# Turning V and the attention probabilities on VectorE in 32x32 blocks instead of on TensorE, with each product with V issued one panel later

## The chip, the core and the metric

The kernel runs on one core of a Trainium2 chip. The core has TensorE (PE in the profile, its weight loads PEld), VectorE (DVE), ScalarE (ACT), GpSimd (POOL) and SyncE (SP), each with its own instruction stream; they meet only at semaphores. Matrix products go from SBUF into the eight banks of PSUM; DMA queues move data between HBM and SBUF. The metric is the device time of one execution in microseconds (us), median of several runs.

## The reference

One layer of a streaming encoder, one step, for 320 tokens (64 sample tokens, then 256 prompt tokens) with a model width of 2048:

```python
n = rmsnorm(h); u = n @ w_in      # columns: qA kA vA qB kB vB forget gateA gateB
oa = band attention, mixer A, 8 heads x 128, with a bias by relative distance
ob = forgetting attention, mixer B, 8 heads x 128, with decay F[t] - F[s]
m = sigmoid(ga) * (oa @ w_a_proj) + sigmoid(gb) * (ob @ w_b_proj);  h += m @ w_o
h += relu(rmsnorm(h) @ w_up)**2 @ w_down
h += (p @ w_ple_proj) * sigmoid(rmsnorm(h) @ w_ple_gate);  y = rmsnorm(h)
```

In every head the probabilities are a softmax over the keys, and the output is probs @ V. Keys, values and forget values are outputs as well. All of it is float32.

## The kernel before

Activations lie feature-major: 16 blocks of 128 features by 320 tokens. A weight matrix is read as panels of 128 output columns; a panel is two slabs of 128x1024 floats (512 KB each), and there are four slots for slabs in SBUF. Each product is made from three single-pass products of rounded parts (hi*hi, hi*lo, lo*hi): SP loads a slab into `w_raw`, ACT copies it rounded into `w_hi` (L622), DVE subtracts to get `w_lo` (L942), and PE runs 24 matmuls of 320 columns on the slab (L389 to L391 in `multiply`), 48 on a panel. Before each half of a panel PE waits for the slab's `w_lo` (semaphore `s_wlo`, a count, so slabs are finished in their order). ACT may overwrite a slot's `w_hi` when PE has finished the slab four before.

The attention is made of 16 units (8 heads by the mixers A and B), and three panels (q, k, v of the next unit) stand beside each. Unit by unit, `evacuate` on DVE takes each panel's sum out of PSUM. Written by hand, the order around unit u is this:

- PE: a panel, then `scores(u)` (three fp32 products and three 128x128 transposes of V through the identity), a second panel, half of the third, `turn(u)` (five transposes of the probabilities), the other half, and `attend(u)` (five fp32 products with V).
- DVE: q out of PSUM, half a panel's split, `logits(u)` (scores plus bias, row maxima), the other half's split, `invert(u)` (reciprocal of the row sums), k out of PSUM, two splits, v out of PSUM, a split, `split_output(u)` (low part of the unit's output, L998), a split.
- ACT: two copies of slabs, `load_unit` (five DMA issues for the next unit), `store_kv` (two DMA issues), a copy of the turned V from PSUM (L680), the three exponentials, three slabs, a copy of the turned probabilities (L693), a slab, `split_output(u)` (high part of the output, L698).
- POOL: `normalise(u)` scales the probabilities by the inverse sums (L1308), then the next bias.

Each engine takes its instructions in the order written; there is no scheduler. `load_unit` waits for the product with V of the unit whose buffers it overwrites. Panels are numbered from T_UNIT = 0; the units take panels 0 to 47, and T_MERGE = 48 starts the gate and merge panels. The first unit and the last are written out apart.

Of the kernel before, what the change touches and what calls it, by code (L numbers as in the profile page):

```python
# [24 lines left out]
P = 128  # L25
D_MODEL = 2048
HEADS = 8
# [91 lines left out]
def hybrid_layer(nc, io):  # L119
    from contextlib import ExitStack  # L120

    with ExitStack() as ctx:
# [63 lines left out]
        o_acc = banks[:, SAMPLE, S1:S1 + TOK]  # L186
# [82 lines left out]
        s_vcopy = sem("value_rows_ready")  # L269
        s_turn = sem("probs_turned")  # L270
        s_tcopy = sem("turned_probs_ready")
# [90 lines left out]
        def _(pe):  # L362
# [36 lines left out]
            def scores(u):  # L399
# [12 lines left out]
                nc.tensor.matmul(banks[:, SAMPLE, S0:S1], q[:, 0:P], k[:, 0:S1], start=True, stop=True)  # L412
                for j in range(3):
                    tr = nc.tensor.transpose(banks[:, VALUES, j * HD:(j + 1) * HD], v[:, j * P:(j + 1) * P], ident[:, :])  # L414
                tr.then_inc(s_score, 1)

            def turn(u):

                pe.wait_ge(s_prob, u.count(3, 3))

                after(pe, s_tcopy, u.count())
                b = banks[:, TURNED, :]

                nc.tensor.transpose(b[:, 0:P], probs[:, 0:P], ident[:, :])
                nc.tensor.transpose(b[:, NEW:NEW + P], probs[:, NEW:NEW + P], ident[:, :])
                nc.tensor.transpose(b[:, P:2 * P], probs[:, P0:P1], ident[:, :])
                nc.tensor.transpose(b[:, 2 * P:3 * P], probs[:, P1:P1 + P], ident[:, :])
                nc.tensor.transpose(b[:, 3 * P:4 * P], probs[:, P1 + P:P2], ident[:, :]).then_inc(s_turn, 1)
# [28 lines left out]
            def merge(t, first=False):  # L457
                multiply(t, o_hi, o_lo, s_olo if first else None, UNITS, second=2 + t.half)
# [40 lines left out]
            unit(Panel(T_UNIT + 3), Unit(0, 0))  # L499
            with pe.Fori(1, HEADS) as i:  # L500
                t = Panel(T_UNIT, 6, i)
                unit(t, Unit(i - 1, 1))
                unit(t.plus(3), Unit(i, 0))
# [111 lines left out]
        def _(act):  # L615
# [60 lines left out]
            def exps(u):  # L676

                act.wait_ge(s_score, u.count(1, 1))
                after(act, s_pv, u.count())
                nc.scalar.activation(v_rows[:, :], banks[:, VALUES, 0:3 * HD], ACT.Copy).then_inc(s_vcopy, 1)  # L680

# [6 lines left out]

            def copy_turned(u):

                act.wait_ge(s_turn, u.count(1, 1))
                after(act, s_pv, u.count())
                nc.scalar.activation(probs_t[:, :], banks[:, TURNED, :], ACT.Copy).then_inc(s_tcopy, 1)  # L693
# [76 lines left out]
            split_weights(Panel(7), (0,))  # L770
            copy_turned(Unit(0, 0))
# [18 lines left out]
            with act.Fori(1, HEADS) as i:  # L790
                t = Panel(T_UNIT, 6, i)
                unit(t, Unit(i - 1, 1), Unit(i, 0))
                unit(t.plus(3), Unit(i, 0), Unit(i, 1))
# [21 lines left out]
            split_weights(t.plus(2), (0,))  # L815
            store_kv(last)
# [3 lines left out]
            split_weights(t.plus(3), (0,))  # L820
            copy_turned(last)
            split_weights(t.plus(3), (1,))
# [113 lines left out]
        def _(dve):  # L936
# [37 lines left out]
            def logits(u):  # L974
# [4 lines left out]
                after(dve, s_turn, u.count())  # L979
# [82 lines left out]
            nc.vector.memset(probs[NEW:P, S0:S1], 0.0).then_inc(s_zero, 1)  # L1062
# [40 lines left out]
            split_weights(Panel(7), (0,))  # L1103
            split_output(Unit(0, 0))
# [334 lines left out]
```

## Time and profile before

| what | value |
|---|---|
| median of 3 runs (lowest to highest) | 1896.57 us (1896.57 to 1896.69) |
| the profiled execution's own time | 1896.45 us |
| its span in the trace, first to last instruction | 1894.6 us |
| granted TensorE clock, mean | 0.998 |
| busy: PE, DVE, ACT, POOL | 1885.0, 893.6, 725.6, 193.1 us |

The span is 1.85 us shorter than the execution's own time. Times inside the trace are counted from the span's start. A busy PE means that one of its pipelined matmuls is in flight; the time from the start of one matmul to the start of the next tells what one costs in the stream.

### The profile page before, as it was taken

Reading aid. Unit: us, or ns where it says so; the run is one execution under the profiler, and the core shown is the slowest. Engines: PE = TensorE matmul, PEld = TensorE weight load, DVE = VectorE, ACT = ScalarE, POOL = GpSimd, SP = SyncE. Lnnn points to the kernel's source line nnn. Section 1 sums busy time; section 2 is a strip of 40 time slices with the busy share of each in tenths; the row PEclk is TensorE's granted clock in tenths of the full one; section 3 lists DMA queues with packets and bytes.
Section 4 is the critical chain, followed back from the end, with each engine's and each line's share of the span. In section 5 each row is a group of like instructions: output and inputs, shape, how many; then the busy total and the mean of one; then the engine's idle time right before and its main releaser. Section 6 shows DMA issues by size and latency. Waiting matters only on the chain.

```text
span 1894.6 us, 34999 instructions
## 1 busy us (share of the span) xinstructions
PE 1885.0 (99%) x12883; PEld 1881.2 (99%) x12883; DVE 893.6 (47%) x1122; ACT 725.6 (38%) x907; POOL 193.1 (10%) x280
## 2 busy tenths in 40 slices
PE   9999999999999999999999999999999999999998
PEld 9999999999999999999999999999999999999998
DVE  8544444444444444555443344434443444555554
ACT  6334444343333333334333333323332333333564
POOL 0111111120000000220000011000100000122121
PEclk9999999999999999999999999999999999999999
DMA  7544444446444444444444444444444444444443
GB/s 263 171 156 162 162 161 162 163 144 213 143 155 136 159 147 145 144 154 159 142 158 147 146 144 153 155 155 133 155 149 157 145 147 147 143 153 153 155 136 100
DMA packets 95043, 292.38 MB, mean 154 GB/s; under 512 B 13168, under 2 KB 26632, under 8 KB 94856
## 3 DMA queue, kind: packets, MB, share of 16 engines
q1 hardware_dynamic: 76496, 275.32, 44.5%
q10 hardware_dynamic: 18520, 16.69, 2.8%
q8 instruction: 18, 0.29, 0.1%
q14 instruction: 9, 0.07, 0.0%
HBM read 284.08 MB, written 9.46 MB: 155 GB/s over the span
## 4 chain that ended last, share of the span: by engine, by line
PE 99%; DVE 0%; DMA 0%; ACT 0%; issue 0%; SPq 0%; ACTq 0%
PE banks L390 31%; PE banks L391 31%; PE banks L389 31%; PE banks L465 0%; PE banks L466 0%; PE banks L467 0%; PE banks L411 0%; PE banks L414 0%; PE banks L412 0%; PE banks L563 0%; PE banks L562 0%; PE banks L561 0%; DMA h<-in_x_t 0%; PE banks L440 0%; PE banks L583 0%; PE banks L439 0%
## 5 line engine op out<-in xcount | busy, mean ns | idle before, releaser
L622 ACT ACTIVATE w_hi<-w_raw 128x1024 fp32r<-128x1024 f32 x510 | 539.1, 1060 | 996.9 <-PE banks L391 988.5
L389 PE MATMUL banks<-x_hi,w_hi 128*128 128x320 f32 x2512 | 780.6, 311 | 0.0
L391 PE MATMUL banks<-x_hi,w_lo 128*128 128x320 f32 x2512 | 776.2, 309 | 0.0
L390 PE MATMUL banks<-x_lo,w_hi 128*128 128x320 f32 x2512 | 776.2, 309 | 0.0
L942 DVE TENSOR_TENSOR w_lo<-w_raw,w_hi 128x1024 fp32r<-128x1024 f32 x510 | 604.2, 1220 | 22.9 <-ACT w_hi L622 22.8
L390 PEld LDWEIGHTS banks<-x_lo,w_hi 128*128 128x128 f32 x2512 | 471.7, 188 | 0.2
L389 PEld LDWEIGHTS banks<-x_hi,w_hi 128*128 128x128 f32 x2512 | 471.7, 188 | 0.2
L391 PEld LDWEIGHTS banks<-x_hi,w_lo 128*128 128x128 f32 x2512 | 471.5, 188 | 0.0
L389 PE MATMUL banks<-o_hi,w_hi 128*128 128x320 f32 x1280 | 395.6, 309 | 0.0
L391 PE MATMUL banks<-o_hi,w_lo 128*128 128x320 f32 x1280 | 395.6, 309 | 0.0
L390 PE MATMUL banks<-o_lo,w_hi 128*128 128x320 f32 x1280 | 395.6, 309 | 0.0
L389 PEld LDWEIGHTS banks<-o_hi,w_hi 128*128 128x128 f32 x1280 | 240.2, 188 | 0.0
L390 PEld LDWEIGHTS banks<-o_lo,w_hi 128*128 128x128 f32 x1280 | 240.2, 188 | 0.0
L391 PEld LDWEIGHTS banks<-o_hi,w_lo 128*128 128x128 f32 x1280 | 240.2, 188 | 0.0
L1169 DVE TENSOR_TENSOR h<-banks,h 128x320 f32 x80 | 39.3, 492 | 263.5 <-PE banks L391 263.5
L1343 POOL TENSOR_TENSOR tmp<-tmp 128x320 f32<-128x320 f32 x64 | 46.1, 721 | 741.6 <-DVE tmp L1183 741.6
L1183 DVE SCALAR_TENSOR_TENSOR tmp<-banks,rstd 128x320 f32<-128x320 f32 x64 | 31.4, 491 | 137.9 <-PE banks L391 137.9
L1332 POOL TENSOR_TENSOR sq<-h 128x320 f32 x47 | 33.9, 720 | 584.8 <-DVE h L1169 504.3
L1126 DVE TENSOR_TENSOR tmp<-banks,rstd 128x320 f32<-128x320 f32 x47 | 23.1, 491 | 127.4 <-PE banks L391 127.4
L1187 DVE TENSOR_TENSOR o_lo<-tmp,o_hi 128x320 f32 (+1 forms) x64 | 31.5, 492 | 104.5 <-ACT o_hi L854 103.2
L390 PE MATMUL banks<-m_lo,w_hi 128*128 128x320 f32 x256 | 79.1, 309 | 0.0
L391 PE MATMUL banks<-m_hi,w_lo 128*128 128x320 f32 x256 | 79.1, 309 | 0.0
(159 smaller groups left out, 1049.6 us busy)
## 6 DMA issues: line engine op xcount, KB each, us to landing
w_raw<-in_w_slabs SPq DMA_DIRECT2D x515, 512.0 KB, 4.1
out_kv_t<-k_t ACTq DMA_DIRECT2D x16, 160.0 KB, 3.6
out_kv_t<-v_t ACTq DMA_DIRECT2D x16, 160.0 KB, 4.3
h<-in_x_t ACTq DMA_DIRECT2D x1, 2560.0 KB, 10.2
out_y<-y_rows SPq DMA_DIRECT2D x8, 256.0 KB, 3.0
h<-in_x_t SPq DMA_DIRECT2D x3, 640.0 KB, 9.1
f_keys<-f_rows ACTq DMA_DIRECT2D x8, 224.0 KB, 3.1
bias_rows<-in_rel_rows ACTq DMA_DIRECT2D x1, 1024.0 KB
```

The costliest lines, as they stand in the source:

```text
L389: nc.tensor.matmul(out, w_hi[:, slot, ws], hi[:, xs], start=k == lo_k, stop=False)
L390: nc.tensor.matmul(out, w_hi[:, slot, ws], lo[:, xs], start=False, stop=False)
L391: mm = nc.tensor.matmul(out, w_lo[:, slot, ws], hi[:, xs], start=False, stop=k == hi_k)
L622: nc.scalar.activation(w_hi[:, slot, :], w_raw[:, slot, :], ACT.Copy).then_inc(s_whi, 1)
L942: nc.vector.tensor_tensor(w_lo[:, slot, :], w_raw[:, slot, :], f32(w_hi[:, slot, :]), ALU.subtract).then_inc(s_wlo, 1)
L1126: nc.vector.tensor_tensor(tm(dst), summed(t, base), rstd[:, :], ALU.mult).then_inc(s_acc, 1)
L1169: nc.vector.tensor_tensor(blk(h, n), summed(t), blk(h, n), ALU.add).then_inc(s_acc, 1)
L1183: nc.vector.scalar_tensor_tensor(out=tm(0), in0=acc, scalar=0.0, in1=rstd[:, :], op0=ALU.max, op1=ALU.mult).then_inc(s_acc, 1)
L1187: nc.vector.tensor_tensor(blk(o_lo, n), tm(1), f32(blk(o_hi, n)), ALU.subtract).then_inc(s_olo, 1)
L1332: nc.gpsimd.tensor_tensor(sq[:, :], blk(h, n), blk(h, n), ALU.mult).then_inc(s_sq, 1)
L1343: nc.gpsimd.tensor_tensor(tm(1), tm(0), tm(0), ALU.mult).then_inc(s_sqr, 1)
```

## The change

The eight TensorE transposes of a unit are gone, and with them the two ACT copies out of PSUM. On DVE, `turn_values` turns V with 16 instructions and `turn_probs` the probabilities with 24; each reads 32 partitions and writes 32 others, three (or two) blocks of 32x32 at a time, from SBUF to SBUF. `attend` of a unit now stands after the first panel of the next unit, just before that unit's `scores`; its accumulator moves to the PSUM bank that held the turned V. `split_output` on ACT and DVE moves with it: on ACT it stands behind the next unit's `load_unit`, on DVE in front of the next unit's `logits`. At the end, the last unit's product stands between the two halves of the first merge panel.

```diff
 def scores(u):                                     # PE
-                after(pe, s_olo, u.count())
-                after(pe, s_vcopy, u.count())
...
-                for j in range(3):
-                    tr = nc.tensor.transpose(banks[:, VALUES, j * HD:(j + 1) * HD], v[:, j * P:(j + 1) * P], ident[:, :])
-                tr.then_inc(s_score, 1)
-            def turn(u):
...
             def attend(u):
-                pe.wait_ge(s_tcopy, u.count(1, 1))
-                pe.wait_ge(s_vcopy, u.count(1, 1))
-                pe.wait_ge(s_logit, u.count(2, 2))
+                pe.wait_ge(s_turned, u.count(1, 1))
+                pe.wait_ge(s_vrows, u.count(1, 1))
+                after(pe, s_olo, u.count())
-            def unit(t, before):
+            def unit(t, earlier, before):
                 mix_in(t)
-                if before:
-                    scores(before)
+                if earlier:
+                    attend(earlier)
+                scores(before)
                 mix_in(t.plus(1))
-                mix_in(t.plus(2), between=(lambda: turn(before)) if before else None)
-                if before:
-                    attend(before)
+                mix_in(t.plus(2))
...
-            mix_in(Panel(T_MERGE), between=lambda: scores(last))
-            mix_in(Panel(T_MERGE + 1), between=lambda: turn(last))
-            attend(last)
-            merge(Panel(T_MERGE + 2), first=True)
+            def last_scores():
+                attend(Unit(HEADS - 1, 0))
+                scores(last)
+            mix_in(Panel(T_MERGE), between=last_scores)
+            mix_in(Panel(T_MERGE + 1))
+            merge(Panel(T_MERGE + 2), first=True, between=lambda: attend(last))
 # ACT
-            def unit(t, before, this):
+            def unit(t, earlier, before, this):
                 split_weights(t.plus(2))
                 load_unit(this)
+                split_output(earlier)
                 store_kv(before)
                 exps(before)
                 split_weights(t.plus(3))
-                split_weights(t.plus(4), (0,))
-                copy_turned(before)
-                split_weights(t.plus(4), (1,))
-                split_output(before)
+                split_weights(t.plus(4))
 # DVE
+            def by_block(t, first, count, stride, at):
+                return t[:, first:first + count * stride].rearrange("p (n c) -> p n c", n=count)[:, :, at:at + 32]
+            def turn_values(u):
+                after(dve, s_pv, u.count())
+                dve.wait_ge(s_acc, u.count(3, T_UNIT + 3))
+                for i in range(4):
+                    for j in range(4):
+                        src = by_block(v_t[u.mixer][32 * i:32 * i + 32], 0, 3, P, 32 * j)
+                        tr = nc.vector.transpose(by_block(v_rows[32 * j:32 * j + 32], 0, 3, P, 32 * i), src)
+                tr.then_inc(s_vrows, 1)
+            def turn_probs(u):
+                dve.wait_ge(s_prob, u.count(3, 3))
+                after(dve, s_pv, u.count())
+                for i in range(4):
+                    for j in range(4):
+                        src = by_block(probs[32 * i:32 * i + 32], P0, 3, P, 32 * j)
+                        nc.vector.transpose(by_block(probs_t[32 * j:32 * j + 32], P, 3, P, 32 * i), src)
+                for i in range(NEW // 32):
+                    for j in range(4):
+                        src = by_block(probs[32 * i:32 * i + 32, 32 * j:32 * j + P], 0, 2, NEW, 0)
+                        tr = nc.vector.transpose(by_block(probs_t[32 * j:32 * j + 32], 0, 2, NEW, 32 * i), src)
+                tr.then_inc(s_turned, 1)
...
-            split_weights(Panel(7), (0,))
-            split_output(Unit(0, 0))
-            split_weights(Panel(7), (1,))
+            turn_values(Unit(0, 0))
+            turn_probs(Unit(0, 0))
+            split_weights(Panel(7))
-            def unit(t, before, this):
+            def unit(t, earlier, before, this):
                 evacuate(t, this, 0)
                 split_weights(t.plus(2), (0,))
+                split_output(earlier)
                 logits(before)
                 split_weights(t.plus(2), (1,))
                 invert(before)
+                turn_values(before)
                 evacuate(t.plus(1), this, 1)
-                split_weights(t.plus(3))
+                split_weights(t.plus(3), (0,))
+                turn_probs(before)
+                split_weights(t.plus(3), (1,))
                 evacuate(t.plus(2), this, 2)
-                split_weights(t.plus(4), (0,))
-                split_output(before)
-                split_weights(t.plus(4), (1,))
+                split_weights(t.plus(4))
...
             last = Unit(HEADS - 1, 1)
             t = Panel(T_MERGE)
-            split_weights(t.plus(2), (0,))
+            split_output(Unit(HEADS - 1, 0))
             logits(last)
+            turn_values(last)
             invert(last)
             gate_logits(t, 0)
-            split_weights(t.plus(2), (1,))
+            split_weights(t.plus(2))
+            turn_probs(last)
             gate_logits(t.plus(1), 2)
             split_weights(t.plus(3))
             split_output(last)
```

The first place is DVE in the loop over heads, behind the reciprocal of the row sums (`inv_sum`), down to the last split of the unit. Before:

```order
L992 RECIPROCAL inv_sum<-exp_sum 128x3 [waits probs_ready,exp_ready]
L972 TENSOR_TENSOR k_t<-banks,rstd 128x320 [waits kv_stored1,scores_ready,slab_multiplied]
L941 REGISTER_ALU
L942 TENSOR_TENSOR w_lo<-w_raw,w_hi 128x1024 [waits slab_hi_ready]
L941 REGISTER_ALU
L942 TENSOR_TENSOR w_lo<-w_raw,w_hi 128x1024 [waits slab_hi_ready]
L972 TENSOR_TENSOR v_t<-banks,rstd 128x320 [waits kv_stored1,scores_ready,slab_multiplied]
L941 REGISTER_ALU
L942 TENSOR_TENSOR w_lo<-w_raw,w_hi 128x1024 [waits slab_hi_ready]
L998 ISA [waits o_hi_ready]
L998 TENSOR_TENSOR o_lo<-banks,o_hi 128x320
```

The same place in the changed kernel (its own line numbers: L913 is the split, L943 takes k and v out of PSUM, L982 to L996 are the block transposes):

```order
L963 RECIPROCAL inv_sum<-exp_sum 128x3 [waits probs_ready,exp_ready]
L982 STREAM_TRANSPOSE v_rows<-v_t 32x3x32 [waits acc_read,attended]
L982 STREAM_TRANSPOSE v_rows<-v_t 32x3x32 x15
L943 TENSOR_TENSOR k_t<-banks,rstd 128x320 [waits kv_stored1,scores_ready,slab_multiplied]
L912 REGISTER_ALU
L913 TENSOR_TENSOR w_lo<-w_raw,w_hi 128x1024 [waits slab_hi_ready]
L992 STREAM_TRANSPOSE probs_t<-probs 32x3x32 [waits attended,probs_ready]
L992 STREAM_TRANSPOSE probs_t<-probs 32x3x32 x15
L996 STREAM_TRANSPOSE probs_t<-probs 32x2x32 x8
L912 REGISTER_ALU
L913 TENSOR_TENSOR w_lo<-w_raw,w_hi 128x1024 [waits slab_hi_ready]
L943 TENSOR_TENSOR v_t<-banks,rstd 128x320 [waits kv_stored1,scores_ready,slab_multiplied]
```

Sixteen block transposes stand in front of the way out for k, and 24 between the two splits that before followed each other; the low part of the output has left this place.

The second place is ACT in the same loop, at the start of a unit whose next unit is of mixer A: the DMA issues of `load_unit` and what follows them. Before (L680 is the copy of the turned V):

```order
L666 DMA v_cache<-in_v_cache 128x128
L671 ISA
L674 ISA [waits acc_read]
L674 DMA out_kv_t<-k_t 128x320
L674 ISA
L674 DMA out_kv_t<-v_t 128x320
L678 REGISTER_ALU
L680 ACTIVATE v_rows<-banks 128x384 [waits attended,scores_ready]
```

In the changed kernel (L638 to L652 are the five issues of `load_unit`, L674 is the high part of the output of the unit before last, L660 the stores):

```order
L638 ISA [waits attended,logits_ready]
L638 DMA bias<-bias_rows 128x192
L639 ISA
L639 DMA bias<-bias_rows 128x128
L640 DMA bias<-bias_rows 128x256
L651 ISA
L651 DMA k_t<-in_k_cache_t 128x128
L652 DMA v_cache<-in_v_cache 128x128
L313 ISA
L674 ISA [waits attended]
L674 ACTIVATE o_hi<-banks 128x320
L657 ISA
```

The high part of the output now stands behind the five issues, and those wait for a product with V (`attended`) that PE runs only at this point of the unit; before, that product lay a panel further back.

## Rows read from the trace of the kernel before

**Rows 1.** The page, busy time, share of the span and instructions of two engines.

```profile
PE 1885.0 (99%) x12883; PEld 1881.2 (99%) x12883; DVE 893.6 (47%) x1122; ACT 725.6 (38%) x907; POOL 193.1 (10%) x280
```

**Rows 2.** Windows, one unit's period: busy us and count of each engine, clock, DMA.

```profile
113.57:137.66 24.09, 24.09 (x171) 24.01 (x170) 10.43 (x16) 8.96 (x15) 2.42 (x5) 1.00 0.51 162
```

**Rows 3.** Timeline of PE in that unit: start us, length us, line, operation, count.

```profile
113.57 0.38 PE L410 MATMUL banks<-k_t,q_t 128*128 128x128 f32 x2
...
114.55 0.49 PE L414 MATMUL banks<-ident,v_t 128*128 128x128 f32 x3
...
125.44 0.27 PE L424 MATMUL banks<-ident,probs 128*128 128x128 f32 x1
...
125.87 0.27 PE L428 MATMUL banks<-ident,probs 128*128 128x128 f32 x1
...
129.50 0.33 PE L438 MATMUL banks<-probs_t,v_cache 128*128 128x64 f32 x2
...
130.76 0.30 PE L390 MATMUL banks<-x_lo,w_hi 128*128 128x320 f32 x1
```

**Rows 4.** Timeline of DVE in the same unit; in brackets idle time before and releaser.

```profile
113.87 0.49 DVE L967 SCALAR_TENSOR_TENSOR q_t<-banks,rstd 128x320 f32<-128x320 f32 x1 [4.75 <-PE banks L391]
114.28 1.22 DVE L942 TENSOR_TENSOR w_lo<-w_raw,w_hi 128x1024 fp32r<-128x1024 f32 x1
115.41 0.55 DVE L980 TENSOR_TENSOR probs<-banks,bias 128x384 f32<-128x384 f32 x1
115.88 0.34 DVE L981 TENSOR_TENSOR probs<-banks,bias 64x192 f32<-64x192 f32 x1
116.14 0.85 DVE L986 TENSOR_REDUCE neg_max<-probs 128x1 f32<-128x128 f32 x3
116.92 1.21 DVE L942 TENSOR_TENSOR w_lo<-w_raw,w_hi 128x1024 fp32r<-128x1024 f32 x1
119.77 0.18 DVE L992 RECIPROCAL inv_sum<-exp_sum 128x3 f32<-128x3 f32 x1 [1.65 <-ACT probs L686]
```

**Rows 5.** Timeline of ACT and its queue in the same unit.

```profile
114.12 0.37 ACTq L652 DMA_DIRECT2D bias<-bias_rows  x1
...
116.76 0.38 ACTq L674 DMA_DIRECT2D out_kv_t<-k_t  x1
...
118.24 0.39 ACT L686 ACTIVATE probs<-probs,neg_max 128x128 f32<-128x128 f32 x1
...
131.00 0.44 ACT L698 ACTIVATE o_hi<-banks 128x320 f32 x1 [0.24 <-PE banks L442]
```

**Rows 6.** Timeline of ACT's queue in a unit that loads for mixer B.

```profile
89.97 0.36 ACTq L658 DMA_DIRECT2D f_keys<-f_rows  x1
...
93.21 0.36 ACTq L674 DMA_DIRECT2D out_kv_t<-k_t  x1
```

**Rows 7.** Timeline of POOL in the unit of rows 3.

```profile
120.17 2.24 POOL L1308 TENSOR_SCALAR probs<-probs,inv_sum 128x128 f32<-128x128 f32 x3 [17.19 <-DVE inv_sum L992]
```

**Rows 8.** Groups by line and shape, DVE: busy us, mean ns | idle before.

```profile
L1011 DVE TENSOR_TENSOR wf<-wf_raw,wf 128x128 fp32r<-128x128 f32 x1 | 0.3, 293 | 3.0 <-ACT wf L711 3.0
```

**Rows 9.** Timeline of DVE around the one memset on partitions 64 to 127.

```profile
34.94 0.22 DVE L1062 MEMSET probs<- 64x192 f32 x1
35.19 0.49 DVE L967 SCALAR_TENSOR_TENSOR q_t<-banks,rstd 128x320 f32<-128x320 f32 x1
35.60 0.48 DVE L972 TENSOR_TENSOR k_t<-banks,rstd 128x320 f32<-128x320 f32 x1
```

**Rows 10.** Timeline of DVE, v of panel 5 out of PSUM.

```profile
57.45 0.49 DVE L972 TENSOR_TENSOR v_t<-banks,rstd 128x320 f32<-128x320 f32 x1 [2.35 <-PE banks L391]
```

**Rows 11.** Windows near the end of the program; columns as in rows 2.

```profile
1883.00:1884.00 1.00, 0.12 (x2) 0.11 (x2) 0.96 (x3) 0.97 (x3) 0.00 (x0) 0.97 0.00 0
1884.00:1885.00 1.00, 1.00 (x6) 1.00 (x6) 0.97 (x2) 0.97 (x2) 0.00 (x0) 0.50 0.29 109
1885.00:1886.00 1.00, 1.00 (x6) 1.00 (x6) 0.97 (x2) 0.95 (x3) 0.00 (x0) 0.50 1.04 385
```

More of the change, by code:

```diff
@@ L407, in scores @@
                 after(pe, s_logit, u.count(2))
-                after(pe, s_olo, u.count())
-                after(pe, s_vcopy, u.count())
                 nc.tensor.matmul(banks[:, SCORES, 0:P], q[:, NEW:NEW + P], k[:, S1:S1 + P], start=True, stop=True)
                 nc.tensor.matmul(banks[:, SCORES, P:P + SEQ], q[:, NEW + P:TOK], k[:, S1:KEYS], start=True, stop=True)
-                nc.tensor.matmul(banks[:, SAMPLE, S0:S1], q[:, 0:P], k[:, 0:S1], start=True, stop=True)
-                for j in range(3):
-                    tr = nc.tensor.transpose(banks[:, VALUES, j * HD:(j + 1) * HD], v[:, j * P:(j + 1) * P], ident[:, :])
-                tr.then_inc(s_score, 1)
-            def turn(u):
[L419 to L428, printed above, removed]
+                nc.tensor.matmul(banks[:, SAMPLE, S0:S1], q[:, 0:P], k[:, 0:S1], start=True, stop=True).then_inc(s_score, 1)
             def attend(u):
-                pe.wait_ge(s_tcopy, u.count(1, 1))
-                pe.wait_ge(s_vcopy, u.count(1, 1))
-                pe.wait_ge(s_logit, u.count(2, 2))
+                pe.wait_ge(s_turned, u.count(1, 1))
+                pe.wait_ge(s_vrows, u.count(1, 1))
+                after(pe, s_olo, u.count())
                 vc = v_cache[u.mixer]
@@ L445, in mix_in, with merge @@
                 multiply(t, x_hi, x_lo, between=between, bank_read=bank_read)
-            def unit(t, before):
+            def unit(t, earlier, before):
                 mix_in(t)
-                if before:
-                    scores(before)
+                if earlier:
+                    attend(earlier)
+                scores(before)
                 mix_in(t.plus(1))
-                mix_in(t.plus(2), between=(lambda: turn(before)) if before else None)
-                if before:
-                    attend(before)
-            def merge(t, first=False):
-                multiply(t, o_hi, o_lo, s_olo if first else None, UNITS, second=2 + t.half)
+                mix_in(t.plus(2))
+            def merge(t, first=False, between=None):
+                multiply(t, o_hi, o_lo, s_olo if first else None, UNITS, second=2 + t.half, between=between)
             def head_step(t, k, slot):
@@ L498, in _ @@
                         token_sums(0, 1)
-            unit(Panel(T_UNIT + 3), Unit(0, 0))
-            with pe.Fori(1, HEADS) as i:
+            unit(Panel(T_UNIT + 3), None, Unit(0, 0))
+            unit(Panel(T_UNIT + 6), Unit(0, 0), Unit(0, 1))
+            unit(Panel(T_UNIT + 9), Unit(0, 1), Unit(1, 0))
+            with pe.Fori(2, HEADS) as i:
                 t = Panel(T_UNIT, 6, i)
-                unit(t, Unit(i - 1, 1))
-                unit(t.plus(3), Unit(i, 0))
+                unit(t, Unit(i - 1, 0), Unit(i - 1, 1))
+                unit(t.plus(3), Unit(i - 1, 1), Unit(i, 0))
             last = Unit(HEADS - 1, 1)
-            mix_in(Panel(T_MERGE), between=lambda: scores(last))
-            mix_in(Panel(T_MERGE + 1), between=lambda: turn(last))
-            attend(last)
-            merge(Panel(T_MERGE + 2), first=True)
+            def last_scores():
[4 more added lines that the diff above has]
+            merge(Panel(T_MERGE + 2), first=True, between=lambda: attend(last))
             mix_in(Panel(T_MERGE + 3))
@@ L784, in unit @@
                 split_weights(t.plus(3))
-                split_weights(t.plus(4), (0,))
-                copy_turned(before)
-                split_weights(t.plus(4), (1,))
-                split_output(before)
-            with act.Fori(1, HEADS) as i:
+                split_weights(t.plus(4))
+            unit(Panel(T_UNIT + 6), Unit(0, 0), Unit(0, 1), Unit(1, 0))
+            unit(Panel(T_UNIT + 9), Unit(0, 1), Unit(1, 0), Unit(1, 1))
+            with act.Fori(2, HEADS) as i:
                 t = Panel(T_UNIT, 6, i)
-                unit(t, Unit(i - 1, 1), Unit(i, 0))
-                unit(t.plus(3), Unit(i, 0), Unit(i, 1))
+                unit(t, Unit(i - 1, 0), Unit(i - 1, 1), Unit(i, 0))
+                unit(t.plus(3), Unit(i - 1, 1), Unit(i, 0), Unit(i, 1))
             def sigmoid(t, src, dst):
@@ L819, in _ @@
             sigmoid(t, 0, 1)
-            split_weights(t.plus(3), (0,))
-            copy_turned(last)
-            split_weights(t.plus(3), (1,))
+            split_weights(t.plus(3))
             sigmoid(t.plus(1), 2, 3)
@@ L978, in logits @@
                 dve.wait_ge(s_bias[m], u.head * (2 + m) + (2 + m))
-                after(dve, s_turn, u.count())
+                after(dve, s_turned, u.count())
                 nc.vector.tensor_tensor(probs[:, P0:P2], banks[:, SCORES, 0:P2 - P0], bias[m][:, P0:P2], ALU.add).then_inc(s_logit, 1)
@@ L1112, in unit @@
                 invert(before)
+                turn_values(before)
                 evacuate(t.plus(1), this, 1)
[L1114 removed]
+                split_weights(t.plus(3), (0,))
+                turn_probs(before)
+                split_weights(t.plus(3), (1,))
                 evacuate(t.plus(2), this, 2)
[L1116 to L1120 removed]
+                split_weights(t.plus(4))
+            unit(Panel(T_UNIT + 6), Unit(0, 0), Unit(0, 1), Unit(1, 0))
+            unit(Panel(T_UNIT + 9), Unit(0, 1), Unit(1, 0), Unit(1, 1))
+            with dve.Fori(2, HEADS) as i:
                 t = Panel(T_UNIT, 6, i)
[L1122 to L1123 removed]
+                unit(t, Unit(i - 1, 0), Unit(i - 1, 1), Unit(i, 0))
+                unit(t.plus(3), Unit(i - 1, 1), Unit(i, 0), Unit(i, 1))
             def gate_logits(t, dst, base=0):
```

25 lines of the change are left out of this document (6 added, 19 removed).

## The prediction

> **What bounds the kernel now.** I read the page first: PE is busy for 1885.0 of 1894.6 us, DVE for 893.6 [rows 1]. A busy PE could still hide waits, so I took the windows of one unit next, from one `scores` to the next: 24.09 us, all of it PE, at full granted clock, while DVE works 10.43 us of it [rows 2]. Then the timelines of the four engines in that unit. On PE each start follows the one before without a gap; DVE and ACT mostly wait for PE (4.75 us before the q row [rows 4]). So whatever PE no longer does is gained, as long as the splits of the weights still arrive before PE asks for them. That second half is where this change is decided.
>
> **What PE loses.** The five transposes of the probabilities start 0.1075 us apart (125.44 to 125.87, four steps [rows 3]). The three of V end 0.49 us after the first starts and one lasts 0.27 alone, so they stand 0.11 apart [rows 3]. Eight at 0.109 are 0.87 us a unit, and sixteen units give 13.9 us. The parts of a unit add up: `scores` without V takes 0.98 (113.57 to 114.55), V 0.33, the probabilities 0.54, `attend` 1.11 (129.50 to 130.76, less one weight matmul of 0.147); 24.09 less these 2.96 leaves 7.04 for a panel and 3.52 for a half, and 7.04 over 48 matmuls is that 0.147. Putting `attend` next to `scores` costs or gives nothing I can see: its matmuls and those of `scores` follow one another at their own rates on both sides now. I bound it by one matmul's 0.15 us either way, 2.4 us in all, and take nothing.
>
> **What ACT loses.** Its two copies from PSUM go. ACT waits for PE anyway, so this gives nothing by itself.
>
> **What DVE gains, and its price.** 40 instructions a unit: 32 on 96 columns, 8 on 64. No row shows a block transpose. Two bounds come from rows:
>
> - Streaming. 64x192 logits start 0.26 us before the next instruction (115.88 to 116.14 [rows 4]). A 128x1024 split lasts 1.22 [rows 4] and a 128x128 subtraction 0.293 [rows 8], so a column costs 0.927/896 = 1.035 ns. Then 0.26 is 0.06 and 192 columns. A transpose of 96 columns would take 0.16, of 64 columns 0.127, and all 40 take 6.1 us.
> - One after another. The subtraction's 0.293 is 0.16 and 128 columns, so 96 columns last 0.26 and 64 last 0.226 from start to end. If each waits for the one before to end, add a gap: the memset on partitions 64 to 127 starts at 34.94 and lasts 0.22, and the next instruction, back on partition 0, starts at 35.19, that is 0.03 after its end [rows 9]. Between 35.19 and 35.60 stand 0.41 us for an instruction that lasts 0.49: those two overlap by 0.08. So 0.29 and 0.257, and 40 take 9.28 + 2.06 = 11.34 us. If a column cost twice as much (no row excludes it), 0.39 and 0.32 would make 15.0.
>
> I take 11.34, because that memset writes another group of partitions than its neighbours, and it was not overlapped [rows 9]. Here each transpose writes another group of 32 partitions than the one before.
>
> The Trainium skill speaks to this in "VectorE: DVE Perf Modes", section "Two Vector instructions with no wait between them": an instruction whose input or output begins in another quadrant of 32 partitions than the last one's starts only when all earlier Vector instructions have finished. By that rule all 40 run one after another; the memset agrees [rows 9], a single case. The section "The three transpose paths" of the same page gives 311 ns for a 128x128 bf16 turn on VectorE; less 32 columns and with the gap that would be an estimated 0.31 us each, T = 12.1 instead of 11.34, and the sum below 42 instead of 30.
>
> **Where that time falls.** Zero is the end of a unit's first panel. PE then runs `attend` (1.11) and `scores` (0.98), two panels, and half of the next unit's first: at 2.09 + 14.08 + 3.52 = 19.69 it needs the split of that panel's second half. On DVE:
>
> - 0.30 q starts (113.57 to 113.87), 0.71 first split, to 1.84 [rows 4].
> - `split_output` of the unit before last is now in front of `logits`. Its product ends at 1.11; today ACT's copy starts 0.39 after that (130.76 less 0.147, to 131.00 [rows 3, 5]). But `load_unit` waits for the same product and stands in front: five issues take 2.64 us (114.12 to 116.76 [rows 5]), 3.24 for mixer B [rows 6]. So the copy starts at 1.5 + 2.64 = 4.14, lasts 0.44, and DVE, idle since 1.84, runs `o_lo` from 4.6 to 5.0. This is a wait the change adds; behind it stand `logits` and all below.
> - `logits` 1.51 (115.41 to 116.92), to 6.5; a split 1.13, to 7.65. The exponentials start when the first maximum is there, 0.73 + 0.27 after `logits` began, at 6.0 (two store issues, 1.09 us, are over by 5.4), and take 1.53 to the reciprocal (118.24 to 119.77 [rows 4, 5]): 7.55, hidden by the split. The reciprocal ends at 7.8.
> - 16 transposes of V, 4.64, to 12.4. POOL's scaling starts 0.4 after the reciprocal and takes 2.24 [rows 7]: 10.3, early enough. k out of PSUM, 0.45, and a split, 1.13: 14.05.
> - 24 transposes of the probabilities, 6.70, to 20.75; the split, 1.22, ends at 21.97.
>
> PE waits 21.97 - 19.69 = 2.3 us, 2.9 in units that load for mixer B, 2.6 on average. In general the wait is T - 9.05 and T - 8.45. After it DVE needs 2.7 us more, to 24.7, and the next unit begins at 23.2 + 2.3 = 25.5, so nothing piles up. The split is not the slab's only follower: SP reloads the slot behind it, but ACT needs that slab a panel and more later, so I cost it at nothing.
>
> The loop and the unit before it hold 14 such units. In 13 the wait is 2.6: 33.8 us. The edges:
>
> - First unit: both turns stand between v of panel 5 [rows 10] and panel 7's splits. They end 0.71 + 11.34 = 12.05 after panel 5, and PE wants them after panel 6, at 7.04: 5.0 us.
> - The 14th: `attend` and `scores` stand between the halves of the first gate panel, so it is `attend` that waits, for the turns' end at 21.3 (mixer B's loads): 1.6 us.
> - Last unit: DVE is free 3.9 us after that `attend` starts; o_lo, `logits`, V, one gate, two splits and 6.70 of turns end at 19.9. PE asks at 3.52 + 7.04 + 3.52 + 2.09 = 16.2: 3.7 us.
>
> Sum: -13.9 + 33.8 + 5.0 + 1.6 + 3.7 = +30.2. Against the profiled execution's own 1896.45 us that makes 1926.7; the median is 0.12 above it, which changes nothing. I say 1926.
>
> From T down, about 16 waits shrink together: the sum is 30.2 - 16 x (11.34 - T), and crosses zero at T = 9.45, that is 0.24 us an instruction.
>
> **Rivals.**
>
> 1. *The transposes stream* (T = 6.1). Then the split that PE wants at 19.69 ends at 10.6 + 6.1 = 16.7, and the first unit's turns at 6.8, before 7.04. No wait is left and the 13.9 us are gained: 1882.5. For it: the DVE instructions that follow one another without a wait overlap [rows 4]. Against it: the memset [rows 9]. It decides for any T below about 8.5; between 9.2 and 9.7 the change comes out within 3.8 us, 0.2%, which is about what this kernel's measurement can tell from no change.
> 2. *The waits also cost the clock.* Near the end PE is busy for 0.12 us of 1883 to 1884, and from 1884 on the granted clock is 0.50, the lower level (1.2 GHz), in two whole windows [rows 11]. If each of about 16 waits of 2.6 us brings as much, at least the 1 us of work lost in two such windows and perhaps 2, the sum rises by 16 to 32: about 1950. For it: a gap under 1 us went before that drop. Against: the stretch before it ran one-column products and transposes, here it is full panels.
> 3. *A column costs double.* T = 15.0: 30.2 + 16 x 3.66 = 89, 1985. Only the lack of a row speaks for it.
> 4. *ACT's late copy weighs less.* If `o_lo` waited only for its product, DVE would be 2.6 us ahead and the waits near zero: -13.9 + about 9 of edges, 1891. The order of the instructions speaks against it: the copy stands behind the issues.
>
> **How the numbers follow.** Forecast, transposes one after another at 0.27 to 0.31 us: 0.53, and its own range is 1911 (T = 10.4) to 1940 (T = 12.1). Clock as well: 0.12. Double columns: 0.04. Streaming: 0.23. Rival 4: 0.03. Between, within 0.2%: 0.05. Faster is 0.23 + 0.03 = 0.26, slower 0.53 + 0.12 + 0.04 = 0.69, same 0.05. To leave out no more than 2 in 10, the range must hold the streaming case below and most of the clock case above: 1882 to 1950.
>
> **What would show it.** Right: block transposes 0.26 us or more from start to start; DVE idle in front of `o_lo` for about 2.7 us, released by ACT; PE idle in each unit in front of its `L388` matmuls, released by a split on DVE, about 2.6 us; no transposes through the identity in the units. Wrong: starts 0.16 apart and a PE without gaps (rival 1), a granted clock under 1 in the units' windows (rival 2), or a wait of PE for anything but a split or the turned probabilities.

## The result, and the profile after

The changed kernel takes 1942.69 us (median of four runs, 1941.35 to 1944.22) against 1896.57 before: 46.1 us more, a ratio of 1.0245 (95% interval 1.0232 to 1.0258). It is slower, for the reason that the prediction gave and for one more that stood among its rivals. The page's busy times, the chain by engine, and the weights' first matmul with the idle time ahead of it and who ended it:

```profile
PE 1892.7 (98%) x12755; PEld 1884.6 (97%) x12755; DVE 1055.4 (54%) x1761; ACT 704.7 (36%) x869; POOL 181.1 (9%) x280
PE 86%; DVE 9%; issue 2%; ACTq 1%; ACT 1%; DMA 0%; POOL 0%; DVEq 0%; SPq 0%; POOLq 0%
L388 PE MATMUL banks<-x_hi,w_hi 128*128 128x320 f32 x2512 | 787.0, 313 | 27.0 <-DVE w_lo L913 27.0
```

PE has 128 instructions fewer, the 16 x 8 transposes, and DVE 639 more [rows 1]: 16 x 40 turns, less a memset that the change drops. DVE's 54% looks harmless, yet it now holds 9% of the chain that ended last. The waits of PE that lie in the units (waited us, times, the longest):

```profile
PE banks L388 <- DVE w_lo L913: 27.0, 13, 2.7
PE banks L419 <- DVE probs_t L996: 9.9, 3, 4.5
```

`L388` is the first of the three products with a weight slab, `L913` DVE's split, `L419` the first matmul of `attend`, `L996` the last series of turns. Thirteen units wait for the split, three edges for the turned probabilities. The new instructions by shape on DVE (busy us, mean ns):

```profile
L992 DVE STREAM_TRANSPOSE probs_t<-probs 32x96 f32<-32x96 f32 x256 | 68.9, 269 | 4.8 <-POOL probs L1313 1.6
L982 DVE STREAM_TRANSPOSE v_rows<-v_t 32x96 f32<-32x96 f32 x256 | 68.6, 268 | 3.2
L996 DVE STREAM_TRANSPOSE probs_t<-probs 32x64 f32<-32x64 f32 x128 | 30.1, 235 | 1.8
```

One unit on DVE, from the end of a first panel (120.77 on PE) on; it answers to [rows 4]:

```profile
121.08 0.49 DVE L938 SCALAR_TENSOR_TENSOR q_t<-banks,rstd 128x320 f32<-128x320 f32 x1 [1.31 <-PE banks L390]
...
126.35 0.49 DVE L969 TENSOR_TENSOR o_lo<-banks,o_hi 128x320 f32 x1 [3.65 <-ACT o_hi L674]
...
129.48 4.49 DVE L982 STREAM_TRANSPOSE v_rows<-v_t 32x96 f32<-32x96 f32 x16
...
135.53 4.51 DVE L992 STREAM_TRANSPOSE probs_t<-probs 32x96 f32<-32x96 f32 x16
140.06 1.97 DVE L996 STREAM_TRANSPOSE probs_t<-probs 32x64 f32<-32x64 f32 x8
142.06 1.23 DVE L913 TENSOR_TENSOR w_lo<-w_raw,w_hi 128x1024 fp32r<-128x1024 f32 x1
```

The three series take 4.49 + 4.51 + 1.97 = 10.97 us, 0.28 and 0.25 from start to start. The idle 3.65 ahead of `o_lo` is ACT's, whose queue shows, in the same unit, a long issue and then the copy that came behind all five:

```profile
123.84 1.13 ACTq L651 DMA_DIRECT2D k_t<-in_k_cache_t  x1
...
125.75 0.44 ACT L674 ACTIVATE o_hi<-banks 128x320 f32 x1 [3.72 <-issue]
```

PE is stopped until the split that begins at 142.06 ends. This is PE in that unit and in the next, and in the next also the granted clock (the last but two of the windows' columns):

```profile
143.34 0.41 PE L388 MATMUL banks<-x_hi,w_hi 128*128 128x320 f32 x1 [2.71 <-DVE w_lo L913]
143.59 0.31 PE L389 MATMUL banks<-x_lo,w_hi 128*128 128x320 f32 x1
...
146.96 0.33 PE L419 MATMUL banks<-probs_t,v_cache 128*128 128x64 f32 x2
```

```profile
169.30 0.64 PE L388 MATMUL banks<-x_hi,w_hi 128*128 128x320 f32 x1 [2.49 <-DVE w_lo L913]
169.74 0.47 PE L389 MATMUL banks<-x_lo,w_hi 128*128 128x320 f32 x1
170.00 0.47 PE L390 MATMUL banks<-x_hi,w_lo 128*128 128x320 f32 x1
...
174.37 0.33 PE L419 MATMUL banks<-probs_t,v_cache 128*128 128x64 f32 x2
```

```profile
168.00:169.00 1.00, 0.00 (x0) 0.00 (x0) 0.98 (x1) 0.00 (x0) 0.00 (x0) 1.00 0.00 0
170.00:171.00 1.00, 1.00 (x5) 1.00 (x5) 1.00 (x2) 0.00 (x0) 0.00 (x0) 0.50 0.40 90
171.00:172.00 1.00, 1.00 (x6) 1.00 (x5) 0.92 (x1) 0.00 (x0) 0.00 (x0) 0.50 0.99 389
173.00:174.00 1.00, 1.00 (x9) 1.00 (x8) 0.00 (x0) 0.00 (x0) 0.00 (x0) 1.00 1.00 381
```

After the first wait the matmuls follow at 0.147 us and the half panel takes 3.62 (143.34 to 146.96). After the second they are 0.267 apart until 172.4: the granted clock is 0.50, the lower level (1.2 GHz), and the same half panel takes 5.07. Nine units in a row look like the second (waits of 1.87 to 2.49; the other eight take 5.14 to 5.16), four like the first (1.26, 1.68, 2.71 and 1.88). So the length of one wait alone does not tell which it will be, and what does tell it stays open here. The first `attend` is an edge where the clock is low too:

```profile
68.27 0.69 PE L419 MATMUL banks<-probs_t,v_cache 128*128 128x64 f32 x2 [4.49 <-DVE probs_t L996]
...
72.76 0.47 PE L389 MATMUL banks<-x_lo,w_hi 128*128 128x320 f32 x1
```

The clock's mean over the span is 0.988; before it was 0.998.

The loss in parts, from the rows of the profiled execution (its span is 1939.5 against 1894.6, 44.9 more, of which 0.4 is left over):

| Part | us |
|---|---|
| eight transposes of 0.109, 16 units | -13.9 |
| PE's waits, 27.0 + 9.9 | +36.9 |
| each of the 16 waits is listed from the modelled end of the matmul before, 0.31 after its start, not 0.147 | +2.6 |
| the first matmul after a wait keeps the next for 0.25, not 0.147 | +1.6 |
| half clock in nine units, 46.3 - 9 x 3.62 | +13.7 |
| half clock at the first `attend` (4.49 to the second weights' matmul, 2.35 where the clock stays, in the experiment with added matmuls) and at the last (3.98 for it and eight matmuls, where 1.22 + 0.1 + 8 x 0.147 = 2.5 are due) | +3.6 |
| sum | +44.5 |

### The profile page after: what moved, and what is told of

The parts are those of the page before. It is cut to its first block, busy times and chain, and to the rows that moved or that the text cites. A ratio compares the mean times of both kernels' runs of the same rounds, so it can differ in the third digit from the quotient of the medians.

```text
span 1939.5 us, 35204 instructions
## 1 busy us (share of the span) xinstructions
PE 1892.7 (98%) x12755; PEld 1884.6 (97%) x12755; DVE 1055.4 (54%) x1761; ACT 704.7 (36%) x869; POOL 181.1 (9%) x280
## 4 chain that ended last, share of the span: by engine, by line
PE 86%; DVE 9%; issue 2%; ACTq 1%; ACT 1%; DMA 0%; POOL 0%; DVEq 0%; SPq 0%; POOLq 0%
PE banks L388 28%; PE banks L389 27%; PE banks L390 27%; DVE probs_t L992 3%; DVE v_rows L982 2%; DVE w_lo L913 2%; DVE probs_t L996 1%; PE banks L445 0%; PE banks L446 0%; PE banks L447 0%; DVE k_t L943 0%; DVE neg_max L957 0%; DVE probs L951 0%; ACTq L651 0%; DMA h<-in_x_t 0%
## 5 line engine op out<-in xcount | busy, mean ns | idle before, releaser
L388 PE MATMUL banks<-x_hi,w_hi 128*128 128x320 f32 x2512 | 787.0, 313 | 27.0 <-DVE w_lo L913 27.0
L913 DVE TENSOR_TENSOR w_lo<-w_raw,w_hi 128x1024 fp32r<-128x1024 f32 x510 | 602.5, 1218 | 20.8 <-ACT w_hi L608 20.3
L388 PEld LDWEIGHTS banks<-x_hi,w_hi 128*128 128x128 f32 x2512 | 477.3, 190 | 30.6 <-DVE w_lo L913 30.4
L389 PEld LDWEIGHTS banks<-x_lo,w_hi 128*128 128x128 f32 x2512 | 477.6, 190 | 0.2
L390 PEld LDWEIGHTS banks<-x_hi,w_lo 128*128 128x128 f32 x2512 | 477.2, 190 | 0.0
L388 PE MATMUL banks<-o_hi,w_hi 128*128 128x320 f32 x1280 | 396.0, 309 | 0.0
L388 PEld LDWEIGHTS banks<-o_hi,w_hi 128*128 128x128 f32 x1280 | 240.7, 188 | 0.0
L1348 POOL TENSOR_TENSOR tmp<-tmp 128x320 f32<-128x320 f32 x64 | 46.2, 722 | 741.6 <-DVE tmp L1188 741.6
L388 PE MATMUL banks<-m_hi,w_hi 128*128 128x320 f32 x256 | 79.1, 309 | 0.0
## 6 DMA issues: line engine op xcount, KB each, us to landing
h<-in_x_t ACTq DMA_DIRECT2D x1, 2560.0 KB, 10.3
```

The lines of the kernel that those rows point to most:

```text
L388: nc.tensor.matmul(out, w_hi[:, slot, ws], hi[:, xs], start=k == lo_k, stop=False)
L389: nc.tensor.matmul(out, w_hi[:, slot, ws], lo[:, xs], start=False, stop=False)
L390: mm = nc.tensor.matmul(out, w_lo[:, slot, ws], hi[:, xs], start=False, stop=k == hi_k)
L913: nc.vector.tensor_tensor(w_lo[:, slot, :], w_raw[:, slot, :], f32(w_hi[:, slot, :]), ALU.subtract).then_inc(s_wlo, 1)
L1348: nc.gpsimd.tensor_tensor(tm(1), tm(0), tm(0), ALU.mult).then_inc(s_sqr, 1)
```

## The experiments

**Nearly no turns.** Theory: the small turns on DVE are the whole loss; the order of the work and what ACT and PE were spared cost nothing.

```diff
-                for i in range(4):
-                    for j in range(4):
+                for i in (3,):          # V: one of 16
+                    for j in (3,):
...                                      # the 24 of the probabilities: one; both tiles are zeroed once
```

> The changed kernel with all but one block transpose of V and one of the probabilities left out in each unit (the output of the attention is then not the reference's); everything else, the new place of the product with V included, stays. Theory (the 11 us of transposes on DVE make a split late, PE waits for it, and the clock falls after the wait): no wait of PE for a split in the units, clock 1.0, and the full gain of the eight TensorE transposes, 13.9 us: 1882 to 1885 us. Rival (the new place of the product, or ACT's new order, is what costs): PE still waits and the time stays above 1930 us.

1882.16 us, a ratio of 0.9927 (0.9911 to 0.9944), 14.1 us faster than before (1896.3, measured beside it); the interval leaves 3 us either way. No unit waits, and the clock is 0.999. So the -13.9 agrees with what is measured, and the new order by itself costs nothing that can be seen.

**Turns within one group of partitions.** Each block is read from the group of 32 partitions that it is written to (in the changed kernel that holds for one block in four), the count and the shapes stay.

```diff
-                for i in range(4):
-                    for j in range(4):
-                        src = by_block(v_t[u.mixer][32 * i:32 * i + 32], 0, 3, P, 32 * j)
+                for j in range(4):
+                    for i in range(4):
+                        src = by_block(v_t[u.mixer][32 * j:32 * j + 32], 0, 3, P, 32 * i)
...                                      # the probabilities likewise
```

> The changed kernel with the same 40 block transposes per unit, but each reads the group of 32 partitions that it writes, and four (or two) in a row stay in one group (so blocks land in other places than the reference needs). Theory (a transpose waits for the one before only where the group of partitions changes): starts 0.16 us apart inside a group and 0.28 where it changes, 40 in about 7.6 us instead of 11.0, below the 8.5 at which PE's waits end: 1883 to 1890 us. Rival (a block transpose takes 0.28 us whatever the groups): 11 us a unit again and 1942 us.

1883.59 us, 0.9934 (0.9917 to 0.9951). The series on DVE, from two units:

```profile
119.87 3.02 DVE L982 STREAM_TRANSPOSE v_rows<-v_t 32x96 f32<-32x96 f32 x16
100.90 3.04 DVE L992 STREAM_TRANSPOSE probs_t<-probs 32x96 f32<-32x96 f32 x16
103.96 1.50 DVE L996 STREAM_TRANSPOSE probs_t<-probs 32x64 f32<-32x64 f32 x8
```

The same 40 instructions take 7.56 us, not 10.97, and PE waits once in all units, 1.1 us ahead of an `attend`. The loss hangs on how long the turns keep DVE, and between 7.56 and 10.97 lies the point where PE begins to wait, where the prediction has it (8.5, and break-even at 9.45); no run narrows it further.

**What makes a small instruction wait for the one before it.** The kernel before, with seven series of six instructions at its end (the calls in short: where each writes, what it reads).

```diff
+ to(one, 0, n),         of(one, ..)          # transposes, one group
+ to(four[n % 4], 1, n), of(one, ..)          # another destination group each time
+ to(one, 2, n),         of(four[n % 4], ..)  # another source group each time
+ to(four[n % 4], 3, n), of(four[n % 4], ..)  # both change together
+ to(every, 4, n),       of(every, ..)        # all 128 partitions
+ to(one, 5, n),         ...                  # a sum of two tensors, one group
+ to(four[n % 4], 6, n), ...                  # the same, another destination group
```

> The kernel before with seven series of six small VectorE instructions at its end, 32 partitions x 96 elements each, each series on a source line of its own; none of them waits for anything. Read is the spacing, (length of the series less one duration) over 5. Series: transposes whose source and destination stay in the same group of 32 partitions; only the destination's group changes at each; only the source's group changes; both change together; transposes over all 128 partitions; a sum of two tensors with all in one group; the same sum with the destination's group changing. Theory (an instruction that writes another group of 32 partitions than the one before it waits for the end of that one): 0.19 without a change, 0.28 where the destination changes, for the sums too (their level may be another), 0.19 where only the source changes. Rival 1 (the crossing from one group to another costs): 0.28 in the second and third series, 0.19 in the first and fourth. Rival 2 (a change on either side costs): 0.28 in the second, third and fourth. Time: at most 12 us above before, not read.

It ran once, in 1898.94 us; read are the spacings. In that order (start, length of the series):

```profile
1887.33 1.06 DVE L1288 STREAM_TRANSPOSE w_raw<-tmp 32x96 f32<-32x96 f32 x6
1888.33 1.64 DVE L1290 STREAM_TRANSPOSE w_raw<-tmp 32x96 f32<-32x96 f32 x6
1889.98 1.67 DVE L1292 STREAM_TRANSPOSE w_raw<-tmp 32x96 f32<-32x96 f32 x6
1891.66 1.68 DVE L1294 STREAM_TRANSPOSE w_raw<-tmp 32x96 f32<-32x96 f32 x6
1893.35 1.08 DVE L1296 STREAM_TRANSPOSE w_raw<-tmp 128x96 f32<-128x96 f32 x6
1894.35 1.05 DVE L1298 TENSOR_TENSOR w_raw<-tmp 32x96 f32<-32x96 f32 x6
1895.33 1.55 DVE L1300 TENSOR_TENSOR w_raw<-tmp 32x96 f32<-32x96 f32 x6
```

From one series' start to the next's, over six: 0.167, 0.275, 0.280, 0.282, 0.167 and 0.163; the last, by its length less 0.247 for one over five, 0.261. My theory, that only the destination's group matters, falls: a new source group costs the same. So does the first rival, that the crossing itself costs: the fourth series never crosses. The second rival holds, a change on either side. A sum of two tensors behaves like a transpose where the destination's group changes; a changed source was not tried with sums. The Trainium skill, "VectorE: DVE Perf Modes", section "Two Vector instructions with no wait between them", names input or output alike, and these series agree with it. Of the prediction's bounds the streaming one (0.16) is the price within one group (0.167), the other (0.29) that with a change.

**The waiting PE is given work.** Theory: part of the loss is the clock, apart from the waits. Fourteen matmuls of no use, into a bank that is free, stand ahead of the second half of the panel where PE waits, 28 ahead of the first `attend`.

```diff
+            def fill(n):
+                for j in range(n):
+                    nc.tensor.matmul(banks[:, TURNED, 0:TOK], x_hi[:, 0:P], x_hi[:, 0:TOK], start=True, stop=True)
...
-                mix_in(t)
+                mix_in(t, between=(lambda: fill(14)) if t.stride or t.first > 6 else None)
                 if earlier:
+                    if not t.stride and t.first == 6:
+                        fill(28)
                     attend(earlier)
```

> The changed kernel with work added on TensorE: 14 matmuls of 320 columns into an unused bank (2.05 us) before the second half of the panel at which PE waits, in 13 units, and 28 before the first product with V. Theory (the wait lets the clock fall to the lower level for about 3 us, some 1.5 us lost each time): the fill stands inside the wait, PE's idle shrinks to under 0.8 us, the clock stays at 1.0, and about 19 us come back: 1921 to 1927 us, faster with more work. Rival (the lower clock has another cause, or costs nothing because DVE sets the pace anyway): 1940 us or more.

1928.95 us, 1.0174 (1.0157 to 1.0191): 13.7 us less than the changed kernel, with more work on PE. What still waits, and one window at the place where the clock was 0.50 above:

```profile
PE banks L419 <- DVE probs_t L1002: 5.9, 3, 4.3
PE banks L388 <- DVE w_lo L919: 3.1, 6, 1.0
```

```profile
169.00:170.00 1.00, 1.00 (x9) 1.00 (x8) 1.00 (x2) 0.00 (x0) 0.00 (x0) 1.00 0.47 106
```

The units' windows all show a granted clock of 1.00 and the mean is 0.997. The time that PE spends while DVE is late is still there, now as matmuls of no use; what went is the slow stretch behind it. So the clock has a part of its own, apart from the waits, and its size is near the 17.3 us (13.7 + 3.6) read from the rows. It is not the whole of them: the last `attend` has no filler, still waits 4.3 and still runs at 0.50 behind that, and the fillers (2.05 us) are a little longer than some waits.

**The output ahead of the loads.** On ACT `o_hi` of the earlier unit goes ahead of the five load issues. This is the prediction's fourth rival, tried from the other side.

```diff
-                load_unit(this)
                 split_output(earlier)
+                load_unit(this)
```

> The changed kernel with one step moved on ScalarE: o_hi of the earlier unit is formed ahead of the five load issues (2.64 us), not behind them, so that VectorE no longer stands 3.6 us idle before o_lo. Theory (VectorE's queue order ahead of split(t+3, second half) is what the unit loses, ScalarE's lateness is only a part): o_lo, the logits and the half split run 2.6 us earlier, but the exponentials now stand behind the loads and stores, so VectorE is held again before the reciprocal and the V turns start only about 0.8 us earlier; the wait of TensorE for w_lo falls from 2.7 at the worst to some 1.2 to 1.9, the sum of its waits from 27 to 12 to 18, the time to 1920 to 1932, and by some more if the clock then holds. Rival (the late o_hi is the whole of the cause): VectorE gains the full 2.6 per unit, TensorE's waits for w_lo go, and only the edges are left: 1895 to 1905. Other rival (o_hi is not on the path at all): 1940 to 1945.

1919.01 us, 1.0118 (1.0103 to 1.0134). PE's waits, and DVE in the unit that begins at 119.39:

```profile
PE banks L388 <- DVE w_lo L913: 17.6, 13, 2.3
PE banks L419 <- DVE probs_t L996: 8.8, 2, 4.5
```

```profile
121.47 0.49 DVE L969 TENSOR_TENSOR o_lo<-banks,o_hi 128x320 f32 x1
...
127.52 0.17 DVE L963 RECIPROCAL inv_sum<-exp_sum 128x3 f32<-128x3 f32 x1 [2.93 <-ACT probs L668]
127.62 4.52 DVE L982 STREAM_TRANSPOSE v_rows<-v_t 32x96 f32<-32x96 f32 x16
```

`o_lo` no longer waits, and 2.93 of the 3.65 us come back a little further on: ACT runs the loads and stores first and the exponentials then, and DVE stands ahead of the reciprocal. V's turns start 8.23 after the unit's beginning, not 8.71. That unit has a long load issue in both kernels (1.11 us here, 1.13 there); in the units from 200 us on, V's turns start at 7.2 to 7.4 instead of 7.9 and 8.35. The 13 waits sum to 17.6, within what was expected, so rival 4 is refuted: moving ACT's copy forward shortens the waits and does not end them. It does not show that ACT is only a part of the cause. DVE still stands 28.5 us ahead of the reciprocal, over 14 units, for ACT (42.6 ahead of `o_lo` in the changed kernel), because the load issues now delay the exponentials instead; what taking those issues off ACT's queue would give, no run tested. That the time came out just below the expected range is the clock: only one unit (waiting 2.29) is followed by a slow half panel, and the mean is 0.994.

**The whole split ahead of the turned probabilities.** Theory: PE waits because the split of panel t+3, second half, is queued behind 24 turns on DVE; the turns themselves have until the next unit's first panel ends.

```diff
-                split_weights(t.plus(3), (0,))
+                split_weights(t.plus(3))
                 turn_probs(before)
-                split_weights(t.plus(3), (1,))
```

> The changed kernel with one thing moved: in the units that go through the common code, DVE turns the probabilities behind both halves of the next panel's split instead of between them. Theory (what costs is one split that stands behind 24 transposes): the split ends at about 16 us after the unit's first panel, PE wants it at 19.7, the turns end at 22.5 and the product wants them at 23.2; no wait in the units, clock 1.0, only the edges remain (about 4.5 us at the first unit, 3 to 6 at the last two): 1888 to 1893 us. Rival (DVE as a whole has too much to do, 21 of 23 us with its waits): the wait only moves, to the next split or to the product with V, and the time stays above 1920 us.

1899.6 us, 1.0017 (1.0008 to 1.0027): 43 us back, but slower than expected. All 13 waits for the split are gone:

```profile
PE banks L419 <- DVE probs_t L996: 10.4, 3, 4.5
```

```profile
129.30 2.35 DVE L913 TENSOR_TENSOR w_lo<-w_raw,w_hi 128x1024 fp32r<-128x1024 f32 x2
131.57 4.50 DVE L992 STREAM_TRANSPOSE probs_t<-probs 32x96 f32<-32x96 f32 x16
136.09 1.98 DVE L996 STREAM_TRANSPOSE probs_t<-probs 32x64 f32<-32x64 f32 x8
138.09 0.49 DVE L943 TENSOR_TENSOR v_t<-banks,rstd 128x320 f32<-128x320 f32 x1
138.50 2.35 DVE L913 TENSOR_TENSOR w_lo<-w_raw,w_hi 128x1024 fp32r<-128x1024 f32 x2
140.77 0.48 DVE L938 SCALAR_TENSOR_TENSOR q_t<-banks,rstd 128x320 f32<-128x320 f32 x1
```

The edges alone eat up the gain: 10.4 us of waits, and the clock that falls behind them (mean 0.996; 1.84 us for six matmuls after one of them, where about 1.0 is due at full clock). DVE no longer stands idle ahead of q. What it has left in the units is its wait for ACT ahead of `o_lo`, 29.8 us over 14 units.

**The edges mended.** The version above, with its three waits taken away. The diff is cut: at the same edges, single steps of DVE and ACT (the low part of the output, v out of PSUM, the reciprocal, a copy out of PSUM) move along.

```diff
             # first unit: DVE turns V while it stood idle; attend half a panel later
-            evacuate(Panel(T_UNIT + 5), Unit(0, 1), 2)
             turn_values(Unit(0, 0))
-            turn_probs(Unit(0, 0))
+            evacuate(Panel(T_UNIT + 5), Unit(0, 1), 2)
             split_weights(Panel(7))
+            turn_probs(Unit(0, 0))
...
             # PE: last but one product behind panel 48, not in its middle
-            mix_in(Panel(T_MERGE), between=last_scores)
+            mix_in(Panel(T_MERGE), between=lambda: scores(last))
+            attend(Unit(HEADS - 1, 0))
...
             # last unit: probabilities turned on PE as before, inside panel 50
-            merge(Panel(T_MERGE + 2), first=True, between=lambda: attend(last))
+            merge(Panel(T_MERGE + 2), first=True, at={SLAB_KB: lambda: turn(last), SLAB_KB + 3: lambda: attend(last)})
```

> The version with the whole split ahead of the turned probabilities, with its three waits at the edges taken away: V of the first unit is turned while VectorE stood idle and its split of panel 7 goes ahead of the turned probabilities, with the first product with V half a panel later; the last but one product with V stands after panel 48, not in its middle; the last unit's probabilities are turned by TensorE and copied by ScalarE as in the kernel before, in the second half of panel 50. Theory (the loss is only waits of TensorE, and the clock that falls after them): the 10.4 us of waits go, the granted clock is back at 0.998, and some 13 of the 14 us of the removed TensorE work stay as a gain: 1884 to 1889, faster than before by 0.4 to 0.65%. Rival (beside the waits, the many small VectorE instructions slow something else, as ScalarE or the transfers): 1893 to 1899 with no wait left in TensorE's list.

1888.23 us, 0.9956 (0.9942 to 0.9969): 8.2 us faster than before, clock 0.999. What still waits in the units:

```profile
PE banks L391 <- DVE w_lo L927: 2.7, 2, 2.2
PE banks L422 <- DVE probs_t L1010: 1.3, 3, 0.8
```

The turns on DVE that made the kernel 46 us slower make it 8 faster, all of them still there but the 24 of the last unit's probabilities: what changed is their place in the queues, and at the edges that of the products with V. Some 6 us to the version without turns remain, about 4 of them these waits; the rest I did not look into.

## Why the prediction was right, and where it fell short

The time, 1942.69, lies in the stated range of 1882 to 1950, but above the forecast's own range of 1911 to 1940, on the side of the second rival, the clock (about 1950).

- *PE loses 13.9.* Right: 14.1 without turns.
- *The turns run one after another, T = 11.34.* Right in kind: 10.97, at 0.28 and 0.25 instead of 0.29 and 0.257. The reason, a new group of 32 partitions each time, was read from one memset [rows 9]; the seven series show it, and add that a new source group costs the same. Rival 3, 0.39 a turn, falls with the same rows. The Trainium skill's 311 ns ("VectorE: DVE Perf Modes", section "The three transpose paths") had made an estimated T = 12.1; the rows differ from it (10.97) and decide. The streaming rival needed turns that stay in one group; with the group changing at every fourth only, T was 7.56 instead of its 6.1, and the time came out near its own (1883.59 against 1882.5).
- *PE waits T - 9.05 or T - 8.45 in 13 units.* Right. With 10.97 these are 1.9 and 2.5; from 196 on the waits alternate between 1.88 and about 2.36, and with the 0.16 of the modelled end that is 2.04 and 2.52. One unit was worse, 2.71: there one load issue on ACT took 1.13 us instead of 0.4, and `o_lo` came late by that (3.65 idle ahead of it; from 200 on 2.8 and 3.4, where I had 2.7 and, for mixer B, 0.6 more). The second cause, ACT's late copy, was real, but moving the copy forward alone does not remove it.
- *The edges, 5.0, 1.6 and 3.7.* With the 0.16 each: 4.65, 1.25 and 4.44. That the sum of 10.3 is met is chance: the first two came out shorter by 0.35 each, the last longer by 0.74.
- *The clock as a rival, not a term.* This is the step that failed, and the prediction's own sign for it is there, a granted clock under 1 in the units' windows (0.50 from 170 to 172). The waits and the removed work give -13.9 + 36.9 + 2.6 = 25.6, 1922 on 1896.45, close to the forecast's 1926; what lifts the time above the forecast's own range (1911 to 1940) is the clock. I had worked out its price (16 to 32, about 1950) and then given it a chance of 0.12, because before each wait PE runs full panels and not one-column products. That reason was wrong: nine units of 13 fall to half the clock behind a wait of about 2 us that has full panels on both sides. With the price's lower end in the sum, 30.2 + 16 = 46.2, the forecast would have been 1942.7. That this is the measured time is chance in its last digits: against the table the other terms were 3.0 too high (30.2 for 27.2) and the price 1.3 too low (16 for 17.3).
- A small term was missing: the first matmul after a wait costs 0.1 us more, 1.6 in all.

## What to carry to other kernels

When an engine that has time to spare takes over work, ask what stands behind that work in its queue, and who waits for it at what moment; a share of 54% says nothing about it. A wait on the engine that bounds the kernel is dearer than its length if the clock falls behind it: here 37 us of waits drew 17 more. Put the long, patient work behind the short work that another engine waits for, and look after the first and the last pass of a loop separately, since they have neither the same slack nor the same order.

## What I had not expected of the hardware

- DVE pays 0.11 us for each small instruction that reads from or writes to another group of 32 partitions than the one before it: 0.28 instead of 0.167 for a transpose of 96 columns. A sum of two tensors that writes to another group pays 0.10 (0.261 instead of 0.163).
- Where no group changes, a transpose of 96 columns costs no more on all 128 partitions than on 32: 0.167 from start to start for both.
- Matmuls of no use made a kernel 13.7 us faster, by keeping the granted clock at 1.00 in the units where it had fallen to 0.50.
